# A hybrid decoder trunk on eight cores: the mixer's first stage reordered, and the sample's probabilities turned on TensorE

## What was changed

Item "in" is split in two, "u" and "in". TensorE's order in an item becomes u, hc, the gates of the channel before, hh, hb. On ScalarE the gates' activations follow the copy of hc, and the root mu stands after the items kv1, kv2 or sa. VectorE does the scan of channel c - 2 (before: c - 1) between the convolution of u and G, and X after G; the tail has two scans. In pass 0 the products kv2 take the places of the pair rotation that come next without moving it on. The sample's probabilities are turned by TensorE, as a product with an identity matrix that is loaded at the start ("tp"), and VectorE copies the result to q_pt_s; the item sa2 stands one item further behind. In the feed-forward the places of sa1, sv, tp and sa2 are j = 5/6/8, 9/10/11, 12/13/15, 16/17/18 and 19/20/21.

```diff
@@ -90,9 +90,10 @@
         self.pairs = 3
         self.k = {"pair": 0, "one": 0}
 
-    def take(self, q, name, key, ends):
-        k = self.k[name]
-        self.k[name] += 1
+    def take(self, q, name, key, ends, ahead=None):
+        k = self.k[name] + (ahead or 0)
+        if ahead is None:
+            self.k[name] += 1
         i = k % self.pairs if name == "pair" else 6 + k % 2
         for b in ((2 * i, 2 * i + 1) if name == "pair" else (i,)):
             for event in self.ends[b]:
...
@@ -271,18 +274,19 @@
                     add("mem_end", l, 0)
                 add("open", l, p)
                 for c in range(NCH):
-                    blocks = [(n, c) for n in ("u", "hc", "hh", "hb")]
-                    add("in", l, p, c, blocks)
+                    add("u", l, p, c, [("u", c)])
+                    if p == 1 and c % 2 == 1:
+                        add("sv", l, 1, 9 + c // 2)
+                    add("in", l, p, c, [(n, c) for n in ("hc", "hh", "hb")])
                     if p == 0:
                         h, w = c // 2, c % 2
                         if c > 0:
                             self.add_kv2(add, l, c - 1)
                         add("kv1", l, w, h, [(("kk", "kv")[w], 2 * h + i) for i in range(2)])
                     elif c % 2 == 1:
-                        add("sv", l, 1, 9 + c // 2)
+                        add("tp", l, 1, 9 + c // 2)
                     else:
-                        if c > 0:
-                            add("sa2", l, 1, 9 + c // 2 - 1)
+                        add("sa2", l, 1, 8 + c // 2)
                         add("sa1", l, 1, 9 + c // 2)
                     if c > 0:
                         add("scan", l, p, c - 1)
@@ -293,9 +297,11 @@
                         self.add_kv2(add, l, 7)
                     if p == 1 and c in (0, 2, 4, 6):
                         add("sa2", l, 1, 12 + c // 2)
-                    if p == 1 and c in (1, 3, 5):
+                    if p == 1 and c in (0, 2, 4):
                         add("sa1", l, 1, 13 + c // 2)
                         add("sv", l, 1, 13 + c // 2)
+                    if p == 1 and c in (1, 3, 5):
+                        add("tp", l, 1, 13 + c // 2)
                 gain(7 * l + 1, "mo1", l, p)
                 gain(7 * l + 2, "mo2", l, p)
                 for b in range(8 + (p == 0)):
@@ -320,21 +326,25 @@
                         norm("pre", 0, 1, (j - 4) // 2)
                         if j == 18:
                             add("pre_end", 0, 1)
-                    if p == 0 and j in (6, 10, 14, 18, 21):
-                        add("sa2", l, 1, (j - 5) // 4)
-                    if p == 0 and j in (3, 7, 11, 15, 19):
-                        add("sa1", l, 1, (j - 3) // 4)
-                        add("sv", l, 1, (j - 3) // 4)
+                    if p == 0 and j in (8, 11, 15, 18, 21):
+                        add("sa2", l, 1, (8, 11, 15, 18, 21).index(j))
+                    if p == 0 and j in (5, 9, 12, 16, 19):
+                        add("sa1", l, 1, (5, 9, 12, 16, 19).index(j))
+                        add("sv", l, 1, (5, 9, 12, 16, 19).index(j))
+                    if p == 0 and j in (6, 10, 13, 17, 20):
+                        add("tp", l, 1, (6, 10, 13, 17, 20).index(j))
                 gain(7 * l + 5, "fo1", l, p)
                 if l == 0:
                     gain(7 * l + 7, "fo2", l, p)
                 for b in (range(8) if p == 0 else (SBLK, 0, 1, 2, 3, 4, 5, 6, 7)):
                     norm("fo", l, p, b)
                     if p == 0 and b % 2 == 0:
+                        if b > 0:
+                            add("sa2", l, 1, 4 + b // 2)
                         add("sa1", l, 1, 5 + b // 2)
                         add("sv", l, 1, 5 + b // 2)
                     if p == 0 and b % 2 == 1:
-                        add("sa2", l, 1, 5 + b // 2)
+                        add("tp", l, 1, 5 + b // 2)
                 add("fo_end", l, p)
         self.xi = {key: i for i, key in enumerate(self.xuse)}
         self.ti = {key: i for i, key in enumerate(self.tuse)}
...
@@ -469,47 +483,52 @@
             for b in {"a": range(4), "b": range(4, 8)}[part]:
                 q.wait_ge(self.xt_sem(("ao", l, p, b)), ("ao", l, p, b))
 
+    def in_ends(self, n, l, p, c):
+        return {"u": ("act_did", "uc0", l, p, c), "hc": ("act_did", "hc", l, p, c), "hh": ("dve_did", "G", l, p, c),
+                "hb": ("dve_did", "ba", l, p, c)}[n]
+
+    def pe_in_all(self, l, p, c, n, j):
+        pe = self.pe
+        b = self.banks.take(pe, "pair", (n, l, p, c), [self.in_ends(n, l, p, c)])
+        dst = self.ps[:, b * 1024:(b + 1) * 1024]
+        self.pe_done(self.pe_group(j, [(dst[:, 0:512], lambda k: self.xnT[:, k, 0:512]),
+                                       (dst[:, 512:1024], lambda k: self.xnT[:, k, 512:1024])])[1], n, l, p, c)
+        self.pe_in_s(l, p, c, n, j)
+
+    def pe_u(self, l, p, c, j):
+        pe = self.pe
+        if c > 0:
+            self.pe_in_all(l, p, c, "u", j)
+            return
+        self.wait_xnT(pe, "in", l, p, "a")
+        dsts = []
+        for i, n in enumerate(("u", "hc", "hh")):
+            b = self.banks.take(pe, "pair", (n, l, p, c), [self.in_ends(n, l, p, c)])
+            dst = self.ps[:, b * 1024:(b + 1) * 1024]
+            dsts.append(dst)
+            self.pe_done(self.pe_group(j + i, [(dst[:, 0:512], lambda k: self.xnT[:, k, 0:512])])[0])
+        self.wait_xnT(pe, "in", l, p, "b")
+        for i, n in enumerate(("u", "hc", "hh")):
+            self.pe_done(self.pe_group(j + i, [(dsts[i][:, 512:1024], lambda k: self.xnT[:, k, 512:1024])])[0], n, l, p, c)
+            self.pe_in_s(l, p, c, n, j + i)
+
     def pe_in(self, l, p, c, j):
-        pe = self.pe
-        xa = lambda k: self.xnT[:, k, 0:512]
-        xb = lambda k: self.xnT[:, k, 512:1024]
-        xs = lambda k: self.xnT[:, k, TP:TP + TS]
-        ends = {"u": ("act_did", "uc0", l, p, c), "hc": ("act_did", "hc", l, p, c), "hh": ("dve_did", "G", l, p, c),
-                "hb": ("dve_did", "ba", l, p, c)}
-        split = c == 0
-        if split:
-            self.wait_xnT(pe, "in", l, p, "a")
-            dsts = []
-            for i, n in enumerate(("u", "hc", "hh")):
-                b = self.banks.take(pe, "pair", (n, l, p, c), [ends[n]])
-                dst = self.ps[:, b * 1024:(b + 1) * 1024]
-                dsts.append(dst)
-                self.pe_done(self.pe_group(j + i, [(dst[:, 0:512], xa)])[0])
-            self.wait_xnT(pe, "in", l, p, "b")
-            for i, n in enumerate(("u", "hc", "hh")):
-                self.pe_done(self.pe_group(j + i, [(dsts[i][:, 512:1024], xb)])[0], n, l, p, c)
-                if p == 0:
-                    self.pe_in_s(l, c, n, j + i, xs)
-                self.weights_over(j + i)
-        for i, n in enumerate(("u", "hc", "hh", "hb")):
-            if split and i < 3:
-                continue
-            if n == "hc" and c > 0:
-                self.pe_gates(l, p, c - 1)
-            b = self.banks.take(pe, "pair", (n, l, p, c), [ends[n]])
-            dst = self.ps[:, b * 1024:(b + 1) * 1024]
-            self.pe_done(self.pe_group(j + i, [(dst[:, 0:512], xa), (dst[:, 512:1024], xb)])[1], n, l, p, c)
-            if p == 0:
-                self.pe_in_s(l, c, n, j + i, xs)
-            self.weights_over(j + i)
-
-    def pe_in_s(self, l, c, n, j, xs):
-        pe = self.pe
-        self.wait_xnT(pe, "in", l, 0, "s")
-        ends = {"u": ("act_did", "uc0s", l, c), "hc": ("act_did", "hcs", l, c), "hh": ("dve_did", "Gs", l, c),
-                "hb": ("dve_did", "bas", l, c)}
-        b = self.banks.take(pe, "one", (n + "s", l, c), [ends[n]])
-        self.pe_done(self.pe_group(j, [(self.ps[:, b * 512:b * 512 + TS], xs)])[0], n + "s", l, c)
+        if c > 0:
+            self.pe_in_all(l, p, c, "hc", j)
+            self.pe_gates(l, p, c - 1)
+            self.pe_in_all(l, p, c, "hh", j + 1)
+        self.pe_in_all(l, p, c, "hb", j + 2)
+
...
@@ -682,7 +701,7 @@
             pe.wait_ge("w_in%d" % ((j + i) % NW), j + i)
         for q in range(2):
             end = ("act_did", "kvo", l, w, h) if q == 0 else ("dve_did", "kvo", l, w, h)
-            b = self.banks.take(pe, "pair", ("kv2", l, w, h, q), [end])
+            b = self.banks.take(pe, "pair", ("kv2", l, w, h, q), [end], None if h + w == 4 else q)
             dst = self.ps[:, b * 1024:(b + 1) * 1024]
             if w == 0:
                 for f in range(4):
@@ -724,9 +743,19 @@
                                     tile_position=(0, 32 * h))
         self.pe_done(ins, "sa1", l, s)
 
+    def pe_tp(self, l, s):
+        pe = self.pe
+        pe.wait_ge("ident_in", 0)
+        pe.wait_ge("dve_did", "ps", l, s)
+        b = self.banks.take(pe, "one", ("tp", l, s), [("dve_did", "pc", l, s)])
+        for mc in range(2):
+            ins = pe.eng.matmul(self.ps[:, b * 512 + mc * 128:b * 512 + (mc + 1) * 128],
```

(113 more changed lines are left out.)

## The program it belongs to

```python
def layer(x, mk, mv, buf_a, buf_b, h0, lw):
    xn = rms_norm(x, g[0])
    proj = xn @ w_in
    hb, hc, hh, u, gc, gr = jnp.split(proj, cuts, axis=-1)
    ya, new_a = causal_dwconv(hc * hh, buf_a, conv_a_w)          # width 3
    y_conv = (hb * ya) @ w_conv_out
    uc, new_b = causal_dwconv(u, buf_b, conv_b_w)                # width 4
    uc = uc + conv_b_b
    hseq, h_last = rg_lru(uc, h0, w_gate_a, b_gate_a, w_gate_x, b_gate_x, lru_lambda)
    y_rnn = hseq @ w_rnn_out
    z = jax.nn.sigmoid(gc) * y_conv + jax.nn.sigmoid(gr) * y_rnn
    x = x + rms_norm(z @ w_mix_out, g[1])
    x = x + rms_norm(cross_attend(rms_norm(x, g[2]), mk, mv, w_q_x, w_o_x), g[3])
    xn = rms_norm(x, g[4])
    gate, up = jnp.split(xn @ w_ffn_in, 2, axis=-1)
    x = x + rms_norm((jax.nn.silu(gate) * up) @ w_ffn_out, g[5])

def rg_lru(u, h0, w_a, b_a, w_x, b_x, lam):
    r = sigmoid(u @ blockdiag(w_a) + b_a); i = sigmoid(u @ blockdiag(w_x) + b_x)
    log_a = -LRU_C * r * softplus(-lam); a = exp(log_a)
    b = sqrt(1 - exp(2 * log_a)) * (i * u)
    h[t] = a[t] * h[t-1] + b[t]

def cross_attend(xn, mk, mv, w_q, w_o):
    s = einsum('bthd,bmhd->bhtm', q, mk) * (MEM_HEAD_DIM ** -0.5)
    p = softmax(s); o = einsum('bthd..', p, mv); return o @ w_o
```

## Where the time went without the edit

| | |
|---|---|
| median of 3 runs | 2790.28 us (lowest 2787.88) |
| the profiled execution's time | 2800.03 us |
| its span on the slowest core | 2798.5 us |
| spans of the eight cores | 2773.3 to 2798.5 us |
| granted TensorE clock, by core | 0.958 to 0.962 |
| busy: PE / DVE / ACT / POOL | 88% / 46% / 40% / 19% of the span |
| chain that ended last: PE / DMA / DVE / ACT / issue | 63% / 9% / 9% / 8% / 6% |

### Profiler output for the unedited kernel

The page is one execution under the profiler, slowest core; times in us unless marked ns, Lnnn a source line. Parts: engine busy times, 40 slices in busy tenths (PEclk is TensorE's granted clock), DMA queues, the critical chain, the costliest instruction groups (busy, mean ns, idle before and its releaser), DMA issues.

```text
span 2798.5 us, 38020 instructions; the slowest of 8 cores (2773.3 to 2798.5 us)
## 1 busy us (share of the span) xinstructions
PE 2448.8 (88%) x13336; PEld 1170.6 (42%) x13336; DVE 1298.8 (46%) x1536; ACT 1132.9 (40%) x1830; POOL 535.5 (19%) x1040
## 2 busy tenths in 40 slices
PE   0899996897888998699989999869979889978998
PEld 0455542443333443355435554334434334434544
DVE  1786266231367527511348842752224863653122
ACT  1786145352367416311238831542224761442111
POOL 0443100221023310021014421002201332001200
PEclk9999998999899999899999999989989999989999
DMA  9778859999554796876646686688974559696612
GB/s 177 126 137 137 173 117 158 172 195 149 154 106 83 137 182 134 169 107 93 147 140 132 125 195 99 141 170 136 149 148 108 92 91 201 137 153 143 102 27 98
DMA packets 302267, 380.67 MB, mean 136 GB/s; under 512 B 170752, under 2 KB 179072, under 8 KB 301056
## 3 DMA queue, kind: packets, MB, share of 16 engines
q0 software_dynamic: 102816, 204.52, 47.4%
q1 hardware_dynamic: 199264, 173.72, 24.3%
HBM read 487.94 MB, written 56.41 MB: 195 GB/s over the span
## 4 chain that ended last, share of the span: by engine, by line
PE 63%; DMA 9%; DVE 9%; ACT 8%; issue 6%; SPq 3%; DVEq 0%; ACTq 0%
PE ps L451 49%; PE ps L574 13%; DMA sb_xnT<-sb_xt 7%; DVE ps L1149 2%; SPq L1736 2%; ACT sb_xt L802 1%; DVE sb_xt L1166 1%; DVE t_ya L1175 1%; DMA q_pt_s<-q_ps_s 1%; DVE t_G L1198 1%; SPq L1722 1%; ACT t_uc L858 1%; ACT t_ya L895 1%; DVE sb_R L1218 0%; PE ps L696 0%
## 5 line engine op out<-in xcount | busy, mean ns | idle before, releaser
L451 PE MATMUL ps<-sb_xnT,sb_wring 128*128 128x512 bf16 (+1 forms) x7488 | 1409.7, 350 | 206.0 <-DMA sb_xnT<-sb_xt 79.1
L451 PEld LDWEIGHTS ps<-sb_xnT,sb_wring 128*128 128x128 bf16 x7488 | 671.2, 99 | 929.5 <-issue 265.2
L1462 POOL DMA_DIRECT2D sb_wring<-wb x528 | 280.2, 535 | 1075.4 <-PE ps L451 898.4
L574 PE MATMUL ps<-t_wfo,sb_R 128*128 128x512 bf16 x1408 | 314.9, 386 | 0.0
L1347 DVE TENSOR_TENSOR sb_R<-ps,t_sg 128x1024 bf16<-128x1024 f32 x76 | 93.1, 1225 | 422.5 <-PE ps L451 422.5
L802 ACT ACTIVATE sb_xt<-ps 128x1024 bf16<-128x1024 f32 x102 | 104.2, 1022 | 428.4 <-PE ps L574 280.0
L451 PE MATMUL ps<-sb_R,sb_wring 128*128 128x512 bf16 x1024 | 229.0, 379 | 0.9 <-ACT t_tc L968 0.9
L1027 ACT ACTIVATE t_sg<-ps 128x1024 f32<-128x1024 f32 x76 | 77.8, 1024 | 349.6 <-PE ps L451 349.4
L574 PEld LDWEIGHTS ps<-t_wfo,sb_R 128*128 128x128 bf16 x1408 | 138.5, 99 | 170.1 <-issue 12.4
L1145 DVE RECIPROCAL sb_stat<-sb_stat 128x1 f32<-128x1 f32 x102 | 16.5, 162 | 324.3 <-ACT sb_stat L806 324.2
L1149 DVE SCALAR_TENSOR_TENSOR ps<-ps,sb_stat,sb_gain 128x1024 f32<-128x1024 f32 x102 | 131.8, 1292 | 53.8 <-DMA sb_x<-xd 43.5
(11 more groups left out here) (140 smaller groups left out, 2385.0 us busy)
## 6 DMA issues: line engine op xcount, KB each, us to landing
sb_wring<-wb POOLq DMA_DIRECT2D x528, 256.0 KB, 6.9
t_wfo<-wb POOLq DMA_DIRECT2D x88, 256.0 KB, 6.4
sb_x<-xd SPq DMA_DIRECT2D x42, 512.0 KB, 5.8
xd<-sb_x SPq DMA_DIRECT2D x33, 512.0 KB, 2.9
q_ckT<-ck POOLq DMA_DIRECT2D x32, 512.0 KB, 9.0
q_cvs<-cv POOLq DMA_DIRECT2D x32, 512.0 KB, 9.1
sb_gain<-gains SPq DMA_DIRECT2D x26, 512.0 KB, 5.5
sb_x<-xp SPq DMA_DIRECT2D x20, 512.0 KB, 10.5
```

The source lines that it names most:

```text
L451: last.append(pe.eng.matmul(dst, w[:, k, :], src(k), start=(k == 0), stop=(k == NCH - 1)))
L574: ins = pe.eng.matmul(self.ps[:, b * 1024 + hf * 512:b * 1024 + hf * 512 + 512], lhs(k), rhs(k)[:, hf * 512:(hf + 1) * 512], start=(k == 0 ...
L1462: pool.eng.dma_start(out=self.wblk(j), in_=self.d["wb"][l, WB_OF[name] + i]).then_inc(*self.C.up("w_in%d" % (j % NW), j, by=16))
```

## On the chip

New time over old: 0.9892, so faster.

The changed kernel takes 2767.41 us (median of 20 runs, lowest 2752.55) against 2797.12 us (median of 20 runs, lowest 2783.96) of the kernel before: ratio 0.9892, 95% interval 0.987 to 0.9914. So it is about 30 us faster (0.0108 x 2797), where 58 were forecast.

A forecast was written before the change was run, and what follows sets the result against it. TensorE, busy 88% of the span, was taken to set the pace, so only its waits could return: 27 + 14 + 28 - 11 = 58 us, giving about 2732 us, range 2695 to 2772.

The forecast's parts named there:

- the turning's own work: Added on TensorE: 32 products that turn the sample's probabilities, about 0.3 us each, 9 us.
- the mixer's ends: End of the mixer's first stage: one scan more stands in the tail, costing about 2 us.
- The items of pass 1: Mixer, pass 1: hc behind u covers TensorE's wait for uc; 18.7 to 16.8 us per item, 27 us returned.
- The slow restarts: Mixer, pass 1: TensorE's 48 matmuls take 12.21 us after a 3.58 us wait, 10.52 after 1.65.
- The items of pass 0: Mixer, pass 0: of 21.8 us per item TensorE waits 1.4; VectorE needs 19.4; about 1.0 returns, 14 us.
- The turning: Sample's probabilities, turned on TensorE instead of by DMA: of 54.5 us of waits, 28 us return with slow restarts.
- the two longest waits: Sample's probabilities: waits of 25.20 and 15.8 us stay, as VectorE waits for x; only 2.7 us each return.
- The strongest way to the other side: Mixer's VectorE and ScalarE chain lasts as long as the old item: only 17 us remain, 2773 us; within 2%: 0.44.

## Review

### Why the prediction was right about the way and wrong about the size

The forecast was 2732 us, 58 us less than before, as 27 us from the items of the mixer's pass 1, 14 us from those of pass 0, 28 us from the waits for the turned probabilities, less 9 us for the turning's own work and 2 us at the mixer's ends. Measured: ratio 0.9892 (0.987 to 0.9914), about 30 us.

**The main cause of the measured outcome.** The kernel is faster because TensorE's new order u, hc, gates, hh, hb covers its wait for ScalarE with a product: an item of pass 1 takes 16.05 us instead of 18.7 and one of pass 0 20.9 instead of 21.8. With the mixer's order alone and the turning left out, two runs took 2756 and 2763 us; the changed kernel's, but for one of 2787, lie between 2753 and 2768. It is only 30 us faster because the other half of the change is worth nothing by itself (ratio 1.0024, interval 1.0002 to 1.0046), and because the mixer gives back at its ends: 4.1 us in each pass 0 and 3.0 in each pass 1. The items return 43 us in all and the ends take 14 of it. Of the mixer's new order only the place of the scans was tried apart; TensorE's order and the places of ScalarE's activations were always changed together.

**The items of pass 1: right in kind, too small in size.** 16.8 us per item were expected, with VectorE (15.5 us of work) and ScalarE (15 us), chained, as the bound. 16.05 were measured: VectorE was busy 14.7 us of an item and ScalarE 13.5, and TensorE, 15.3 us busy, is still the bound, idle for little more than the 0.5 to 1.0 us in which it waits for the copy of hc. Over the seven steps of both layers that is about 31 us instead of 27 (123.0 to 107.5 us from the first to the last u). The slow restarts after each wait went with the waits, as the sum had it.

**The items of pass 0: right in size, lost behind.** The seven steps of a pass became 5.5 to 6.2 us shorter, 11.7 in both layers where 14 were expected (VectorE's work in an item, taken as 19.4 us, was 18.5 in the kernel before). But first stage and z stage together are only 3.1 us shorter (559.7 to 556.6), since the ends take 8 of it back.

**The mixer's ends: the first step that failed.** The sum had 2 us there; 14 were measured (4.1 + 4.1 + 3.0 + 3.0). Two things meet there. VectorE now carries a scan of 3.6 us ahead of G, and so reaches the last product of the convolution later; and TensorE, with no u and hc left to put in between, comes to the gates of channel 7 and to the first z product earlier. It then waits for banks that VectorE has still to free: 3.64 us in pass 0, about 5 us in pass 1 (before the change 2.8). The 2 us of the sum were for one scan more in the tail; that VectorE also frees the banks later there was not in it. Each of these waits costs more than its length: after the 5.31 us one, 32 matmuls took 9.60 us instead of 7.07. With the scans put back at their old place and all else as changed, the ratio is 0.9837 (0.98 to 0.9874), the end of pass 1 is 2.5 us shorter and that of pass 0 1.4 us, and the item step is no longer anywhere (in pass 0 it falls from 20.9 to 20.3 us). So the part "scans one item later" costs some 13 us (mean span over the runs 2744.3 against 2731.2), about 8 of them at the ends, and buys nothing: the scan's operands were ready at the old place. The rest of pass 0's loss, 2.7 us, stays with the scans back; there TensorE waits 3.37 us for VectorE's copy of the second kv2 product, whose bank pair the new rotation hands to the gates. That this wait would go with another rotation was not tried.

**The turning: the second step that failed.** 28 us less 9 were expected. By itself the turning returned nothing (ratio 1.0024), and beside the new order between nothing and about 11 us. That the two longest waits, 25.2 and 15.8 us, were not the transposing DMA's but those of a late load of x was right: VectorE had waited 23.41 us for x ahead of the first, and on TensorE the turning waited 28.5 and 10.6 us at the same place. The short waits did go. But each long wait was to shrink by 2.7 us, and on the mean of the eight cores they grew: the waits of more than 5 us for the probabilities came to 31.6 us in the profile of the kernel before, to 39.8 us with the turning alone and to 37.4 us in the changed kernel, while the short ones, 14.6 us, vanished. So about half of what the short waits returned stood in the long ones again. That TensorE merely comes earlier to a place where the load of x decides is a reading of this, which no run tests. The two output stages still became 15.0 us shorter from the profile before to that of the turning alone, but beside the new order only 9.1 us (238.9 to 229.8). The 9 us of the turning's own work were right: 64 matmuls of 219 ns, two of them 0.28 us. What the sum left out is that the items moved: in pass 1 the score product now stands directly behind the weighted sum of the sequence before, and in the z stages, where the DMA engines are busy all the time (the profile gives them a share of 1.07 between 970 and 1030 us of the kernel before), TensorE reached it ahead of the loads of ck and cv, waited 2 to 3 us and restarted slowly. First and z stages of pass 1 became 11.5 us longer. That this is the places' effect and not the product's is read from the waits, not from a run that separates them.

**A term that the sum did not have: the phase of a bank counter.** The kv2 products no longer advance the pair rotation. The counter enters the next stage, which rotates over four pairs instead of three, by 14 steps less, and 14 is 2 more than a multiple of four. In pass 0 of layer 0 the attention stage then holds other banks at its end, and the sample's products behind it and their loads of weights start earlier, among its transposing DMAs (on core 4, 122 us after the last z instead of 132; with the counter moved on, 127). The stretch to the feed-forward grew from 138.0 to 153.0 us, of which the feed-forward gave back 8. That those loads hold up the transposes is read from this order of events and was not tried apart. In layer 1 the shift is 28, a multiple of four, and nothing moved (145.0 and 144.0 us). But pass 1 of layer 0 has the shift of 14 too, and its stretch did not grow (142.1 and 141.5 us), so the phase costs only together with something that pass 0 has; what that is stays open. With the counter moved on by 6 the stretch of pass 0 was 139.7 us, without the turning 139.5. The net loss of 7 us is not settled as well as that: the shift returned 4.0 us of it beside the turning and 5.7 without, and in the mean span over the runs 5.6 and 0.9 us.

**The strongest way to the other side** was that the chain through VectorE and ScalarE lasts as long as the old item, which would have given 2773 us. That did not happen in the steady state; at the ends, a backlog of the same chain did.

### What to carry to other kernels

When a reordering lets the bounding engine run faster, work out the last item of the stage as carefully as the steady one: the same banks and semaphores are met there without the work that covered them, and an engine that was set one step behind owes that step at the end. Delay an operation only if its operands are late where it stands; here the delay was tried together with the order that made it needless, and the order alone did better. Where buffers rotate by a counter, a change in the number of takes anywhere shifts every later stage, and can, though it need not, change its time; compare the stages that the change does not touch before explaining the ones that it does. Compare a profiled execution with the other runs of its kernel before reading small differences between two profiles: here one profile was 13 us longer than its kernel's mean.

### What the runs showed of the hardware

The price of a wait on TensorE. The changed kernel, core 7, around the wait at the end of pass 1 (stretch, length, busy time of each engine with its instructions, granted clock, DMA share, GB/s):

```profile
893.50:900.50 7.00, 6.98 (x34) 3.23 (x35) 6.79 (x7) 5.29 (x6) 0.21 (x1) 1.00 0.29 59
```

```profile
903.00:906.80 3.80, 0.00 (x0) 0.00 (x0) 3.24 (x5) 3.77 (x4) 1.98 (x4) 0.79 0.93 165
906.90:911.00 4.10, 4.10 (x10) 1.40 (x11) 4.00 (x3) 4.07 (x5) 0.43 (x1) 0.50 1.10 207
911.00:916.00 5.00, 5.00 (x22) 2.18 (x21) 4.33 (x3) 3.26 (x3) 1.58 (x2) 0.90 0.10 19
```

The clock stands at 1.00 (2.4 GHz) while TensorE is busy, falls during the wait, is 0.50 (1.2 GHz) for the first 4.1 us behind it, in which 10 matmuls pass, and then returns. That accounts for the 2.5 us by which 9.60 exceeds 7.07. After the wait of 3.30 us in the kernel with the scans back, 32 matmuls took 8.75 us. The Trainium skill, page "TensorE: Matmul & The Clock Gate", section "Wait — 56ns, not 53.3ns?", gives 426.7 ns from start to start of matmuls of 512 columns at 1.2 GHz and 215.7 ns at 2.4 GHz. The trace agrees: behind the wait the loads of weights, one for each matmul, start at 907.25 us and, ten later, at 911.52, 427 ns apart, and 7.07 us over 32 matmuls is 221 ns.

Moving the scan also moved a cost that I had not priced. VectorE's convolution taps, by the groups of the profile's page, first of the kernel before and then of the changed one:

```profile
L1175 DVE SCALAR_TENSOR_TENSOR t_uc<-t_U,sb_vec,t_uc 128x1024 f32<-128x1024 f32 x96 | 141.8, 1477 | 25.6 <-ACT t_uc L858 11.0
...
L1175 DVE SCALAR_TENSOR_TENSOR t_ya<-t_G,sb_vec,t_ya 128x1024 f32<-128x1024 f32 x64 | 82.2, 1285 | 46.0 <-ACT t_ya L895 42.5
```

```profile
L1216 DVE SCALAR_TENSOR_TENSOR t_uc<-t_U,sb_vec,t_uc 128x1024 f32<-128x1024 f32 x96 | 123.5, 1286 | 50.6 <-ACT t_uc L891 20.7
...
L1216 DVE SCALAR_TENSOR_TENSOR t_ya<-t_G,sb_vec,t_ya 128x1024 f32<-128x1024 f32 x64 | 95.8, 1496 | 23.2 <-ACT t_ya L933 13.9
```

A tap is one multiplication and addition of a convolution. It costs 1285 ns alone and about 200 ns more on the mean where GpSimd casts the scan beside it; with the scan, the cast moved from the taps of uc to those of ya, and the cost with it. At the end of pass 1 in the changed kernel the tap at 901.51 us, beside a cast that began at 901.34, took 1.93 us, and the next one 1.28. In the kernel with the scan of channel 5 put off, the two last taps of ya, with no cast beside them, took 2.67 us instead of 3.32 or more. The Trainium skill, page "SBUF — State Buffer", section "SBUF: two separate sides", says that GpSimd and VectorE share one pair of ports, as an exclusive lock, when VectorE reads two operands from SBUF, as these taps do, and GpSimd reads SBUF, as its cast does. The numbers agree with a lock in that some taps are whole (1285 ns) and others are held, though no run here shows the lock itself.
